# First feed-forward units taken in pairs by column halves, with bursts, sums and recurrence steps reordered

### What does this kernel compute?

```python
def modulate(x, g, shift, scale):
    return rms_norm(x, g) * (1 + scale[:, None, :]) + shift[:, None, :]

def swiglu(h, w_gu, w_d):
    gu = h @ w_gu
    g, u = gu[..., :D_FF], gu[..., D_FF:]
    return (jax.nn.silu(g) * u) @ w_d

# each layer l, with mod = (silu(c) @ ada_w[l] + ada_b[l]) cut into 9 vectors per sequence
hh = modulate(x, norm_g[l, 0], mod[:, 0], mod[:, 1])
x = x + 0.5 * mod[:, 2, None] * swiglu(hh, ffn_w_gu[l, 0], ffn_w_d[l, 0])
hh = modulate(x, norm_g[l, 1], mod[:, 3], mod[:, 4])
m = rglru_mixer(hh, ...) if l == 0 else diff_attn_mixer(hh, ..., k_all, v_all, ...)
x = x + mod[:, 5, None] * m
hh = modulate(x, norm_g[l, 2], mod[:, 6], mod[:, 7])
x = x + 0.5 * mod[:, 8, None] * swiglu(hh, ffn_w_gu[l, 1], ffn_w_d[l, 1])
```

### What does the change do?

The first two units behind the norm of each feed-forward part are taken together (`first_pair`): first column half of both units, then second half of both, each unit's two tiles in banks 0+m and 2+m. A half is gated and multiplied as soon as it is there (`pair_gate`, `pair_prod`, `pair_hi`, `pair_lo`), in place in `sg`. The second unit's split is moved up for it. Bursts of a first unit or pair go ahead of its first half; the burst at unit 109 is dropped and one is added at unit 130. In the last unit of a stage the first sums go later (`k == kt - 2`), the last ones behind the unit. The first unit of the recurrence's output product goes by k over both tiles. In the recurrence, the argument of the gelu (`gelu_arg`) and the tanh go ahead of the product of state and gate, and ScalarE's table is loaded ahead. In the first norm half, DVE makes two gains ahead in place of one. Key pages of the second sample go ahead of the last four value pages of the first. POOL's `pair_lo` (the low part of one half of one unit), `split_half` and the moved `gelu_arg` and `product` bodies are left out below.

```diff
@@ -63,9 +63,10 @@
-BURST_UNITS = (3, 8, 13, 18, 23, 34, 46, 55, 61, 67, 73, 80, 88, 95, 100, 104, 109, 122)
+BURST_UNITS = (3, 8, 13, 18, 23, 34, 46, 55, 61, 67, 73, 80, 88, 95, 100, 104, 122, 130)
 BURSTS = {u: g + 2 for g, u in enumerate(BURST_UNITS)}
-GROUP_LOADS = {(1 if g == 2 else 46 if g == 8 else BURST_UNITS[g - 3] + 4): g for g in range(2, 20)}
+GROUP_LOADS = {(1 if g == 2 else 46 if g == 8 else 128 if g == 19 else BURST_UNITS[g - 3] + 4): g
+               for g in range(2, 20)}
...
@@ -392,7 +400,7 @@
-                                sp.wait_ge(sems["ada_done"], N_MOD_TILES // 8)
+                                sp.wait_ge(sems["ada_done"], N_MOD_TILES // 8 - 1)
...
@@ -411,10 +419,12 @@
-                    for p in range(N_PAGES):
+                    for p in range(4):
                         v_load(0, p)
...
                         k_load(1, g)
+                    for p in range(4, N_PAGES):
+                        v_load(0, p)
...
@@ -485,20 +495,22 @@
-            def part(j, t, n, k, rhs_hi, rhs_lo, k_tiles):
+            def part(j, t, n, k, rhs_hi, rhs_lo, k_tiles, bank=None):
...
                 whi, wlo = w_hi[j][:, k, P * t:P * t + P], w_lo[j][:, k, P * t:P * t + P]
-                out = ps[:, 2 * t + n, 0:TH]
+                out = ps[:, 2 * t + (n if bank is None else bank), 0:TH]
                 pe.matmul(out, whi, rhs_hi[:, k, cols], start=(k == 0), stop=False)
...
-            def first_unit(u, j, norm, sums, between=None):
+            def first_unit(u, j, norm, sums):
...
                 pe.wait_ge(sems["s1_free"], u + CREDITS["s1_free"])
+                ada_burst(BURSTS[u])
+                last_sums(sums, 1)
...
@@ -509,14 +521,38 @@
-                        if (n, k) == (0, 1) and sums:
-                            last_sums(sums, 1)
-                        if (n, k) == (0, 3) and between:
-                            between()
+                ada_turn(BURSTS[u])
+            def first_pair(u, norm, sums, between=None):
+                pe.wait_ge(sems["w_lo"], u + 1 + CREDITS["w_lo"])
+                pe.wait_ge(sems["s0_free"], u + CREDITS["s0_free"])
+                pe.wait_ge(sems["s1_free"], u + CREDITS["s1_free"])
+                if u in BURSTS:
+                    ada_burst(BURSTS[u])
+                if sums:
+                    last_sums(sums, 1)
+                for n in range(2):
+                    for m in range(2):
+                        if n == 0 and m == 1:
+                            pe.wait_ge(sems["w_lo"], u + 2 + CREDITS["w_lo"])
+                        if n == 1:
+                            pe.wait_ge(sems["pair_prod"], 2 * pairs[u] + m + 1)
+                        if n == 1 and m == 0:
+                            pe.wait_ge(sems["norm_s"], norm + 1)
+                        for k in range(KT):
+                            if m == 0:
+                                pe.wait_ge(sems["norm_lo"], 16 * norm + 8 * n + k + 1)
+                            for t in range(2):
+                                mm = part(m, t, n, k, hh_hi, hh_lo, KT, bank=m)
+                                if k == KT - 1 and n == 1:
+                                    mm.then_inc(sems["w_done" if t else "out0_full"], 1)
+                            if (n, m, k) == (0, 0, 3) and between:
+                                between()
+                        if n == 0:
+                            mm.then_inc(sems["pair_full"], 1)
                     if n == 0 and u in BURSTS:
-                        ada_burst(BURSTS[u])
-                if u in BURSTS:
-                    ada_turn(BURSTS[u])
+                        ada_turn(BURSTS[u])
...
@@ -527,11 +563,23 @@
-                        if n == 1 and k == 1:
+                        if n == 1 and k == kt - 2:
                             acc_sums(st)
-                        if n == 1 and k == kt - 3:
-                            last_sums(st, 0)
                     mm.then_inc(sems["w_done" if n else "half_full"], 1)
+                last_sums(st, 0)
+            def unit_by_k(u, j, first):
+                pe.wait_ge(sems["w_lo"], u + 1 + CREDITS["w_lo"])
+                pe.wait_ge(sems["s0_free"], u + CREDITS["s0_free"])
+                pe.wait_ge(sems["s1_free"], u + CREDITS["s1_free"])
+                for k in range(KT):
+                    pe.wait_ge(sems["h_lo"], first + k + 1 + CREDITS["h_lo"])
+                    for t in range(2):
+                        for n in range(2):
+                            mm = part(j, t, n, k, h_hi, h_lo, KT)
+                        if k == KT - 1:
+                            mm.then_inc(sems["w_done" if t else "out0_full"], 1)
...
@@ -647,6 +699,8 @@
+                        elif s["u"] == u_out and m == 0:
+                            unit_by_k(u0, 0, h_all - kt)
...
@@ -866,6 +931,26 @@
+                    if s["u"] in pairs and not freed and k in (4, 6):
+                        split_half(s["u"] + 1, 1, (k - 4) // 2)
+            def pair_gate(u, m, n):
+                if n == 0:
+                    act.wait_ge(sems["pair_full"], 2 * pairs[u] + m + 1)
+                else:
+                    act.wait_ge(sems["out0_full"], u + m + 1)
+                act.activation(sg[1 - n][:, TH * m:TH * m + TH], ps[:, m, 0:TH], ACT.Silu)\
+                   .then_inc(sems["s0_free" if n else "pair_gate"], 1)
+            def pair_hi(u, m, n):
+                if n == 0:
+                    act.wait_ge(sems["pair_prod"], 2 * pairs[u] + m + 1)
+                else:
+                    act.wait_ge(sems["s1_free"], u + m + 1 + CREDITS["s1_free"])
+                act.activation(h_hi[:, m, TH * n:TH * n + TH], sg[1 - n][:, TH * m:TH * m + TH], ACT.Copy)\
+                   .then_inc(sems["h_hi" if n else "pair_hi"], 1)
...
@@ -895,7 +980,15 @@
+                    elif u0 in pairs:
+                        split_unit((u0 // 2, u0 + 1), 1)
+                    if u0 in pairs:
+                        if u0 in BURSTS:
+                            ada_rows(BURSTS[u0])
+                        pair_gate(u0, 0, 0)
                     norm_second(s)
+                    if u0 in pairs:
+                        pair_gate(u0, 1, 0)
...
@@ -904,7 +997,16 @@
-                    for i in range(0, s["units"] // 2):
+                    if u0 in pairs:
+                        for m in range(2):
+                            pair_hi(u0, m, 0)
+                        pair_gate(u0, 0, 1)
+                        look_ahead(u0, 0, 1)
+                        pair_hi(u0, 0, 1)
+                        pair_gate(u0, 1, 1)
+                        pair_hi(u0, 1, 1)
+                        act.wait_ge(sems["h_lo"], h0 + 2 + CREDITS["h_lo"])
+                    for i in range(1 if u0 in pairs else 0, s["units"] // 2):
...
@@ -1004,14 +1107,14 @@
+                            gelu(n + 1)
                             product_hi(n, j)
-                            gelu(n + 1)
                     split_unit((u0 // 2 + KT // 2, u0 + KT), 0)
...
                     square_y(KT - 1)
+                    gelu(KT - 1)
                     product_hi(KT - 2, 0)
-                    gelu(KT - 1)
...
@@ -1279,11 +1382,26 @@
-                norm_gain(s, 0, 0)
-                for k in range(1, KT):
+                for k in range(2):
                     norm_gain(s, 0, k)
-                    norm_low(s, 0, k - 1)
-                norm_low(s, 0, KT - 1)
+                for k in range(2, KT):
+                    if k >= 4:
+                        dve.wait_ge(sems["norm_lo"], 16 * s["norm"] + k - 3)
+                    norm_gain(s, 0, k)
+                    norm_low(s, 0, k - 2)
+                for k in range(KT - 2, KT):
+                    norm_low(s, 0, k)
+            def pair_prod(u, m, n):
+                if n == 0:
+                    dve.wait_ge(sems["pair_gate"], 2 * pairs[u] + m + 1)
+                else:
+                    dve.wait_ge(sems["w_done"], u + m + 1 + CREDITS["w_done"])
+                    dve.wait_ge(sems["s0_free"], u + m + 1 + CREDITS["s0_free"])
+                both = sg[1 - n][:, TH * m:TH * m + TH]
+                dve.tensor_tensor(both, both, ps[:, 2 + m, 0:TH], ALU.mult)\
+                   .then_inc(sems["s1_free" if n else "pair_prod"], 1)
...
@@ -1309,6 +1427,8 @@
+                    if k == 3 and s["u"] in pairs:
+                        pair_prod(s["u"], 0, 0)
...
@@ -1366,7 +1486,13 @@
+                    if u0 in pairs:
+                        split_unit(u0 + 1, 1)
                     norm_second(s)
+                    if u0 in pairs:
+                        if u0 in BURSTS:
+                            ada_bias(BURSTS[u0])
+                        pair_prod(u0, 1, 0)
...
@@ -1375,7 +1501,11 @@
-                    for i in range(0, s["units"] // 2):
+                    if u0 in pairs:
+                        pair_prod(u0, 0, 1)
+                        split_unit(u0 + 2, 0)
+                        pair_prod(u0, 1, 1)
```

(62 more changed lines are left out.)

### What did one profiled run look like?

One profiled execution on the slowest core, in us unless ns is written; L12 is line 12 of the kernel. 1 busy time (PEld: TensorE's weight loads), 2 busy tenths in 40 slices (PEclk: granted clock), 3 DMA queues, 4 the chain that ended last, 5 costly groups with the idle time before them and its releaser, 6 DMA issues.

```text
span 2483.3 us, 41990 instructions
## 1 busy us (share of the span) xinstructions
PE 2342.4 (94%) x18402; PEld 2212.3 (89%) x18402; DVE 984.8 (40%) x1617; ACT 766.0 (31%) x1021; POOL 152.4 (6%) x125
## 2 busy tenths in 40 slices
PE   5999999999899999998989999998788899999998
PEld 4999999998789999998989999998644499999998
DVE  5222232587542322236342322326456654232325
ACT  4221212367332122124432122124434433212122
POOL 0000100000001010000001000010000100001000
PEclk9999999999899999999999999999899999999999
DMA  8432343212332432433432334322599511222221
GB/s 331 150 130 108 126 153 144 82 58 80 130 136 86 153 136 86 153 136 110 167 124 104 151 138 153 136 73 94 182 378 418 223 69 68 86 85 86 86 77 64
DMA packets 64553, 338.38 MB, mean 136 GB/s; under 512 B 8050, under 2 KB 12274, under 8 KB 34930
## 3 DMA queue, kind: packets, MB, share of 16 engines
q1 hardware_dynamic: 61426, 330.97, 35.3%
q10 hardware_dynamic: 2944, 4.72, 0.5%
HBM read 328.44 MB, written 7.23 MB: 135 GB/s over the span
## 4 chain that ended last, share of the span: by engine, by line
PE 83%; DVE 9%; ACT 4%; issue 2%; DMA 1%; SPq 1%; POOL 0%; DVEq 0%; ACTq 0%; POOLq 0%
PE ps L481 48%; PE ps L484 24%; PE ps L458 2%; PE ps L493 1%; DVE w_lo L1226 1%; PE ps L495 1%; PE ps L494 1%; ACT w_hi L808 1%; PE ps L695 1%; DMA ada_pro<-in_ada_w 1%; DVE xc L1440 1%; DVE hf L1261 1%; DVE hh_lo L1269 1%; PE ps L684 1%; PE ps L727 0%
## 5 line engine op out<-in xcount | busy, mean ns | idle before, releaser
L481 PE MATMUL ps<-hh_hi,w_hi 128*128 128x288 f32 x3200 | 900.6, 296 | 18.1 <-DVE w_lo L1226 7.8
L481 PE MATMUL ps<-hh_lo,w_hi 128*128 128x288 f32 x3200 | 900.4, 296 | 0.0
L484 PE MATMUL ps<-hh_hi,w_lo 128*128 128x288 f32 x3200 | 681.4, 294 | 0.0
L481 PEld LDWEIGHTS ps<-hh_hi,w_hi 128*128 128x128 f32 x3200 | 603.5, 189 | 24.8 <-issue 9.9
L481 PEld LDWEIGHTS ps<-hh_lo,w_hi 128*128 128x128 f32 x3200 | 603.9, 189 | 0.1
L484 PEld LDWEIGHTS ps<-hh_hi,w_lo 128*128 128x128 f32 x3200 | 515.6, 189 | 0.0
L1226 DVE TENSOR_TENSOR w_lo<-raw,w_hi 128x2048 fp32r<-128x2048 f32 x164 | 375.9, 2292 | 315.6 <-ACT w_hi L808 304.3
L481 PE MATMUL ps<-h_hi,w_hi 128*128 128x288 f32 x1568 | 440.2, 295 | 11.4 <-POOL h_lo L1654 11.4
L481 PE MATMUL ps<-h_lo,w_hi 128*128 128x288 f32 x1568 | 440.6, 296 | 0.0
L808 ACT ACTIVATE w_hi<-raw 128x2048 fp32r<-128x2048 f32 x164 | 312.8, 1907 | 324.9 <-PE ps L484 313.8
L484 PE MATMUL ps<-h_hi,w_lo 128*128 128x288 f32 x1568 | 332.9, 293 | 0.0
(11 more groups left out here) (207 smaller groups left out, 1775.0 us busy)
## 6 DMA issues: line engine op xcount, KB each, us to landing
raw<-in_w_gu SPq DMA_DIRECT2D x88, 1024.0 KB, 4.8
ada<-in_ada_w SPq DMA_DIRECT2D x76, 1024.0 KB, 10.8
raw<-in_w_d SPq DMA_DIRECT2D x32, 1024.0 KB, 4.8
kr<-in_k_cache SPq DMA_DIRECT2D x64, 512.0 KB, 6.9
vr<-in_v_cache SPq DMA_DIRECT2D x64, 512.0 KB, 6.9
raw<-in_w_d SPq DMA_DIRECT2D x16, 768.0 KB, 4.3
raw<-in_w_in SPq DMA_DIRECT2D x8, 1024.0 KB, 5.1
raw<-in_w_kv SPq DMA_DIRECT2D x8, 1024.0 KB, 4.8
```

What stands on the lines that cost most here:

```text
L481: pe.matmul(ps[:, 2 * s + n, 0:TH], whi, r[:, k, TH * n:TH * n + TH], start=(k == 0 and r is rhs_hi), stop=False)
L484: mm = pe.matmul(ps[:, 2 * s + n, 0:TH], wlo, rhs_hi[:, k, TH * n:TH * n + TH], start=False, stop=(k == k_tiles - 1))
```

### How fast was the old version?

| | before |
|---|---|
| median of 3 runs | 2484.01 us |
| lowest, highest | 2480.96, 2487.26 us |
| profiled execution, its own time | 2485.17 us |
| its span | 2483.3 us |
| mean granted clock of TensorE | 0.981 |
| PE busy | 2342.4 us (94%) |
| DVE busy | 984.8 us (40%) |
| ACT busy | 766.0 us (31%) |
| POOL busy | 152.4 us (6%) |
| DMA | 338.38 MB, mean 136 GB/s |

### What happened to the run time?

The kernel now needs 1.8% less time.

| | before | after |
|---|---|---|
| median | 2484.18 us (4 runs) | 2439.20 us (4 runs, 2436.78 to 2440.93) |
| ratio of the two | | 0.9817, 95% interval 0.9805 to 0.983 |
| span of the profiled execution | 2483.3 us | 2435.0 us |
| PE busy / span less PE busy | 2342.4 / 140.9 us | 2329.3 / 105.7 us |
| mean granted clock | 0.981 | 0.989 |

Of the 48.3 us between the profiled executions, 35.2 are idle time of PE and 13.1 its busy time. It makes the same 18402 matmul records in both, so the fall in busy time goes with the clock; experiment e4_filler tests this.

A forecast was written before the change was run, and what follows sets the result against it. PE was taken as the bound, busy 2342.4 of 2483.3 us; 10 + 2 + 4 + 5.5 + 2 + 5 = 28.5 us off, perhaps 3 from the clock, some discounted for new waits, gave 2457 us, range 2440 to 2477.

The forecast's parts named there:

- the clock, 3 to 4 us lost around each norm, gives perhaps 3 back: Around the norms, PE's lowered clock loses 3 to 4 us each; the change was to win back perhaps 3 us.
- what was discounted for new waits of the pair: Some unstated time taken off the gain for new waits, such as ACT for POOL in the pair.
- 2 us in the other stages: In stages without a pair, a 3.63 us burst ahead of a half fills the statistics wait: 2 us off.
- The later first sums: Later sums take away the L571 waits behind the first, 25.6 - 21.6 = 4 us.
- the wait between the halves: At norms without a pair, the burst ahead no longer fills the wait between first and second half.
- Pairs, forecast at 2 to 3 us each, 10 in all: At four feed-forward norms, about 6.4 us more first-half work for PE each; 2 to 3 us each, 10 in all.
- the second half wait for the first half's products: In a pair, the second half waits for pair_prod behind the fourth gain, which limits the pair's gain.
- The recurrence, forecast at 2 us: In the recurrence PE idles 15.2 us in 129; the gelu order may give 2 us more.
- The output product by k, forecast at 5.5 us: Recurrence's output unit has 7/8 of its work before the last h_lo, not 7/16: 5.5 of 10.7 us wait go.
- Sums and key pages, forecast at 4 and 5 us: Later sums remove 4 us of L571 waits; key pages landing 2 MB earlier save 5 of an 11.0 us wait.

The follow-up runs named there:

- e4_filler: The kernel before with five matmuls of unread results added at the start of each first unit but unit 0: 2478.82 us, ratio 0.9986 to before.

### Why the forecast of 2457 us missed the 2439 us measured

**What was right.** The direction was, and so was the bound: PE bounds the kernel, its products don't change, and only its 140.9 us of idle time and its clock could give. The forecast took 28.5 us off the idle time, and it fell by 35.2. Its terms were less close than their sum: the recurrence gave more than forecast and its output product less, and that these made up for each other is luck.

**The main cause.** Two parts carry the larger half of the 45.0 us, and each was undone alone: with the bursts (and the second sums) back between the halves the kernel took 2452.6 us, 13.4 more than the changed one; with the feed-forward pairs undone it took 2453.2 us, 14.0 more. The burst, 3.6 us of work that is ready, fills the 2.8 us in which PE otherwise waits for a norm's first half, and behind it that half ran at a clock of 1.00, where its first 5.2 us had a mean of 0.72. The pair puts 6.4 us of ready products ahead of the second half and the second unit's weights. A kernel with both undone was not run, so that the two add up to 27.4 us is not shown.

**The step that failed: "the clock, 3 to 4 us lost around each norm, gives perhaps 3 back".** PE's busy time fell by 13.1 us, with the same products. The forecast gave no reason for 3: at its own 3 to 4 us for each of eight norms, 24 to 32 us were at stake. Of the 21.3 us by which the two profiled executions lie further apart than the 27 forecast, this term is 10.1. Idle time is 6.7. The last 4.5 us are what was discounted for new waits of the pair; in the trace after no wait on its gates or products is above 0.2 us.

**That the clock costs by itself** is shown by a run: behind the 2.8 us gap at the key/value norm PE made its first k steps at a mean clock of 0.72, a stretch partly at 1.2 and partly at 2.4 GHz. Five useless matmuls per norm, put into that gap of the kernel before, kept the clock at 1.00 and made that kernel 4.5 us faster (0.9976 to 0.9995 of before). The Trainium skill, "TensorE: Matmul & The Clock Gate", Part 1 ("What's actually happening"), calls the throttled clock the default state, from which activity releases it; the filler's trace agrees with that: the same products, 1.00 in place of 0.72.

**Bursts ahead, forecast at "2 us in the other stages".** In the idle time this came about as said, and the clock came on top. The three stages with a norm and no pair (the recurrence, keys and values, queries) gained 12.0 us, 6.2 of PE's idle time and 5.8 of its busy time. The later first sums, a term of their own, are 4.0 of the 6.2, which leaves 2.2. The forecast had the wait between the halves come back; it is 1.4 us in each of these stages, and 0.6 us stand ahead of each burst besides. It is no longer than that mostly because the second sums, right behind the burst, come sooner: at the key/value norm VectorE waited 2.28 us for ScalarE in the first half before, and 0.47 after. Which share of that is the clock's and which the place of the sums was not taken apart.

**Pairs, forecast at 2 to 3 us each, 10 in all, are worth 14.** Three of the four were sized right: 3.4, 2.9 and 3.0 us by the traces with and without them. The third, at unit 88, gave 9.1. The forecast had the second half wait for the first half's products; no such wait above 0.2 us is in the trace (1.1 us for the second unit's weights remain at units 46 and 130). What it left out is the wait for the second unit's low weights, which the pair covers (1.5 us at unit 46, 3.5 at 88 when the pairs are undone). At 88, besides, the burst ahead fills nothing, as the 4.2 us wait for the slots comes before it: with the burst ahead and no pair, the stage around unit 88 took 5.1 us more than in the kernel before (74.4 against 69.3 us from unit 88 to 92).

**The recurrence, forecast at 2 us, gave about 6:** over its units 36 to 43 the changed kernel gets ahead of the one before by 6.1 us more (7.6 to 13.7). Its chain held a table load of 1.28 us of ScalarE between the product and the tanh, which the costliest groups of the profile's page don't show. Moving the tanh ahead or loading the table early each takes it off: without the early load the changed kernel took 2438.5 us, without the new order 2438.6. PE is then the bound: in the 96.8 us from 511.0 us on it is busy for 96.80, where it was for 92.88 before.

**The output product by k, forecast at 5.5 us, gave nothing measurable:** with that unit by tiles again, the kernel took 2438.4 us. The forecast counted the products that are ready ahead of the last h_lo, but by k the unit needs both slots at its start, and so waits 4.5 us for gy. In its place it wins about 4 us in the traces; the run without it has 5.1 us more of idle time and 5.3 us less of busy time, at a higher clock.

**Sums and key pages, forecast at 4 and 5 us, came about as said:** the wait for rstd outside the start-up, 4.0 us, is gone, and the one for the key pages fell from 11.0 to 5.3 us. The pages were not tested alone; kernels with the old order waited 8.5 and 11.0 us there, those with the new one 5.3 to 7.2.

How what is left of the 45.0 us divides among the recurrence, the first sums, the norm's order of steps and the pages rests on the traces before and after, and not on runs.

### What carries over to other kernels?

Put ready work of another kind ahead of a wait for a norm, not behind it, and look behind each gap of PE for the granted clock: with the gap of 2.8 us filled, and nothing else changed, the half behind it took 7.9 us in place of 9.2. Check what the filler itself stands behind; a burst that comes after the wait fills nothing. List the table loads on the chain of a loop that ScalarE and VectorE bound, and look whether two edits that each take one off are both needed.

### What did the runs show of the hardware?

- Behind a gap of 2.8 us in PE's work the clock was 0.72 over the next 5.2 us; behind one of 1.39 us between the halves it was 1.00 (1128.6 to 1135.3 us of the changed kernel). The gap's length alone doesn't settle it: behind one of 1.60 us ahead of the recurrence's second unit (505.5 to 510.7 us of the changed kernel) it was 0.67, and behind the same gap of 2.9 us in the key/value units it was 0.58 over the next 3.6 us in the changed kernel and 1.00 in the run with the output product by tiles. Where the traces of those two runs differ by a step of 1.3 to 1.6 us in the same stage, PE's busy time differs by it. Behind the 4.2 us gap at unit 88 the burst itself ran at 0.52 (1240 to 1244 us), nearly all at 1.2 GHz, and took nearly 3 us more than at unit 80, as the chain of waits of the changed kernel shows (start us, us, what):

```profile
1116.54 3.66 PE ps L468 x64
...
1238.02 6.49 PE ps L468 x64
```

- Matmuls whose results nobody reads (10 records, 2.1 us) kept the clock at 1.00 at five norms, as the burst of useful ones did.
- A table load of ScalarE took 1.28 us each time. Where its operand was ready, the next function began at once (548.46 + 1.28, then 549.76). The Trainium skill, "ScalarE: Activation LUTs", section "What ACT_TABLE_LOAD costs", states about 1283 ns for the load and about 1380 ns more of drain: the trace agrees with the first, and shows no such drain between the load and the tanh.
